# The three products of a split GEMM in another order: by moving operand, by alternating token tiles, and with every second column held

## The chip, the cores and the metric

The kernel runs on one core of a Trainium2 chip. The metric is device time in microseconds. Three executions of the kernel before took 2286.51, 2287.70 and 2287.71 us; the median is 2287.7 us.

## The reference, cut to what matters

Two transformer-like blocks are computed over 256 tokens with model width 2048, all in float32: a block with latent attention and a gated delta rule side by side, then a feed-forward part, and a second block (a gated MLP with a spatial mix). The three GEMMs that the change touches are these:

```python
# first block, feed-forward (D = 2048, D_FF = 5632)
h = _rmsnorm(x, norm_ffn[l]) * (1.0 + sc_f) + sh_f
gate, up = jnp.split(h @ w_gate_up[l], 2, axis=-1)      # FFN in
x = x + gt_f * ((jax.nn.silu(gate) * up) @ w_down[l])   # down
...
# second block (D_INNER = 4096): the last GEMM
x = x + (y * jax.nn.silu(gate)) @ w_out
return _rmsnorm(x, final_norm)
```

## The kernel before, in words

**Split GEMM.** Every float32 operand of a large GEMM is kept as two parts, a high part rounded to TensorE's fp32r format and a low part that holds the rest. A product is the sum of three: high by high, high by low and low by high. Activations lie transposed in SBUF, the contraction on the partitions and 256 tokens along the free axis, in pairs of tiles: `HTh`/`HTl` (the normed inputs), `R2h`/`R2l` (8 contraction tiles, among others the product `y` of the second block) and `aTh`/`aTl` (the FFN's hidden activations, called "ff"). Weights arrive as 1 MB pieces in `RAW`. ScalarE casts half a piece into `WH` (L1481), and VectorE subtracts to get `WL` (L1928).

**Jobs, halves and products.** A `Job` is one GEMM of 256 tokens by 512 output columns. It has `nkt` contraction tiles of 128. `Schedule` writes the order of all work out by hand, and each engine's program follows the same list of steps. The step "half" takes up to two contraction tiles. For a job of side "tok" it goes over each contraction tile `kt`, then over the two token tiles `tt`, and issues three matmuls. Each holds 128 token columns of the activation as the stationary operand and moves 512 weight columns. They accumulate into the token tile's own PSUM bank, and the last one of the half raises the semaphore "half". The order is high by high (L1201), activation high by weight low (L1202), activation low by weight high (L1203). For a job of side "ch" the weight is held and 256 token columns are moved (L1213 to L1215), and for the small job "sm" 80 columns are held (L1206 to L1208).

**Which jobs.** "gate" and "up" read `HTh`/`HTl` under the name "h2": 11 jobs each, `nkt` 16. "down" reads `aTh`/`aTl`: 12 jobs in three parts, `nkt` 16, 16 and 12, four jobs to a part. "wout" reads `R2h`/`R2l` under the name `("y", n)`: 16 jobs, `nkt` 8. The first gate job and the last job of each of the two blocks are run by blocks: one token tile at a time.

**Turning the hidden activations.** The step "hl" transposes the finished activations, which have tokens on the partitions. For each of the 11 chunks of "ff" there are two groups of four 128x128 transposes (`four`, L1122) into one of banks 4 to 7. Transpose q writes 128 adjacent columns, token tile q % 2 of contraction tile q // 2. Then ScalarE copies the bank to `aTh` (L1670) and VectorE subtracts into `aTl` (L2265). These groups stand in TensorE's stream between halves. TensorE waits for the weights only at the beginning of a half, on the semaphore "lo" of L1928.

Of the kernel before, what the change touches and what calls it, by code (L numbers as in the profile page):

```python
# [11 lines left out]
P = 128  # L12
T = 256
# [1094 lines left out]
    return L.aTh, L.aTl, 0  # L1108


def pe_program(e, L, S, sch):
    W = Waits(e, S)
    bank, ident, ones = L.bank, L.ident, L.ones
# [6 lines left out]
    def four(dst, src):  # L1120
        for i, s in enumerate(src):
            t = e.transpose(dst[:, i * P:(i + 1) * P], s, ident)  # L1122
        return t

    for step in sch.steps:
# [9 lines left out]
        elif kind == "mod":  # L1135
            ci, q = args[:2]
            if q is None:
                n, i = (4 if ci == 1 else 5), args[2]
# [36 lines left out]
        elif kind == "half":  # L1175
            hid, where = args[:2]
            tiles = args[2:] or (0, 1)
# [15 lines left out]
            for k in range(nk):  # L1193
                kt = t0 + k
                first, last = kt == 0, kt == j.nkt - 1
                ah, al = xh[:, x0 + kt, :], xl[:, x0 + kt, :]
                if j.side == "tok":
                    for tt in tiles:
                        o = b[tt][:, 0:j.n]
                        s = slice(tt * P, tt * P + P)  # L1200
                        e.matmul(o, ah[:, s], hi[:, k, :], start=first, stop=False)  # L1201
                        e.matmul(o, ah[:, s], lo[:, k, :], start=False, stop=False)  # L1202
                        i = e.matmul(o, al[:, s], hi[:, k, :], start=False, stop=last)  # L1203
                elif j.n == 80:
                    o = b[0][0:80, 0:T]
                    e.matmul(o, hi[:, k, :], ah, start=first, stop=False)  # L1206
                    e.matmul(o, hi[:, k, :], al, start=False, stop=False)
                    i = e.matmul(o, lo[:, k, :], ah, start=False, stop=last)  # L1208
                else:
                    for cb in range(j.n // P):  # L1210
                        o = b[cb // 2][:, (cb % 2) * T:(cb % 2) * T + T]
                        s = slice(cb * P, cb * P + P)
                        e.matmul(o, hi[:, k, s], ah, start=first and cb % 2 == 0, stop=False, skip_group_check=True)  # L1213
                        e.matmul(o, hi[:, k, s], al, start=False, stop=False, skip_group_check=True)  # L1214
                        i = e.matmul(o, lo[:, k, s], ah, start=False, stop=last, skip_group_check=True)  # L1215
# [26 lines left out]
        elif kind == "kp":  # L1242
            W.wait_ge("kp_dup", 2)
            take(6)
            bk = bank[6]
            for bb in range(2):
                i = e.transpose(bk[:, 64 + P * bb:64 + P * bb + P], L.KP[:, bb, :], ident)
            i.then_inc(S["kp_t"], 1)
            held[6] = [("kpt", 4)]

        elif kind == "qpt":
            W.wait_ge("rope", 24)
            for g in range(2):
                take(4 + g)
                four(bank[4 + g], [L.QP[:, q % 2, (2 * g + q // 2) * P:(2 * g + q // 2 + 1) * P] for q in range(4)]
                     ).then_inc(S["qp_t"], 1)
                held[4 + g] = [("qpt", g + 1)]

        elif kind == "att":
            i, = args  # L1260
            if i >= 3:
                h = i - 3
                p, bk = L.PT[h % 2], bank[7]
                W.wait_ge("pt", h + 1)
                W.wait_ge("vm_a", 2)
                W.wait_ge("vm_d", 2)
                take(7)
                e.matmul(bk[:, 0:P], L.VM[:, 0, h * P:(h + 1) * P], p[:, 0:P], start=True, stop=True)
                e.matmul(bk[:, P:T], L.VM[:, 0, h * P:(h + 1) * P], p[:, P:2 * P], start=True, stop=False)
                e.matmul(bk[:, P:T], L.VM[:, 1, h * P:(h + 1) * P], p[:, 2 * P:3 * P], start=False, stop=True  # L1270
                         ).then_inc(S["att_o"], 1)
                held[7] = [("att_lo", h + 1)]
            if 2 <= i < NH + 2:
                h = i - 2
                W.wait_ge("prn", 2 * h + 2)
                take(6)
                four(bank[6], [L.PR[h % 2][:, q * P:(q + 1) * P] for q in range(3)]).then_inc(S["p_t"], 1)
                held[6] = [("pt", h + 1)]
            if i < NH:
                h = i  # L1280
                bk = bank[4 + h % 2]
                W.wait_ge("qpt", 2)
                W.wait_ge("kpt", 4)
                W.wait_ge("qk_a", 4)
                W.wait_ge("qk_d", 4)
                take(4 + h % 2)
                for blk, c0, n in ((0, 0, P), (1, P, T)):
                    q = slice(blk * P, blk * P + P)
                    o = bk[:, c0:c0 + n]
                    e.matmul(o, L.qT[:, h, q], L.kT[:, h, 0:n], start=True, stop=False, skip_group_check=True)  # L1290
                    t = e.matmul(o, L.QPT[:, h // 2, q], L.KPT[h % 2][:, 0:n], start=False, stop=True, skip_group_check=True)
                t.then_inc(S["sc"], 1)
                held[4 + h % 2] = [("pexp", 2 * h + 2)]

        elif kind == "nat":
            n, = args
            cv = L.CV[n % 2]
            W.wait_ge("cv_s", n + 1)
            for bb in range(2):
                take(4 + bb)  # L1300
                four(bank[4 + bb], [cv[:, i * T + bb * P:i * T + bb * P + P] for i in range(4)]).then_inc(S["nat_t"], 1)
                held[4 + bb] = [("nat_c", 2 * n + bb + 1)]

        elif kind == "cell":
            pe_cell(e, L, S, W, held, args)

        elif kind == "og_t":
            tt, g = args
            i = 2 * tt + g
            o = L.NAT["q"][:, tt, 4 * g:4 * g + 4, :]  # L1310
            W.wait_ge("og_z", i + 1)
            take(4 + i)
            four(bank[4 + i], [o[:, h, :] for h in range(4)]).then_inc(S["og_t"], 1)
            held[4 + i] = [("og_lo", i + 1)]

        elif kind == "hl":
            name, c, g, num = args
            src = L.MX[c % 2] if name == "mix" else L.AN if name == "ff" else L.YN
            if name == "mix":
                W.wait_ge("mx", 4 * c + 4)  # L1320
            elif name == "ff":
                W.wait_ge("an", 2 * c + 2)
            else:
                W.wait_ge("yn", 2 * c + 2)
            n = 4 + (num - 1) % 4
            take(n)
            four(bank[n], [src[:, q % 2, (2 * g + q // 2) * P:(2 * g + q // 2 + 1) * P] for q in range(4)]
                 ).then_inc(S["hl_t"], 1)
            held[n] = [("hl_lo", num)]

        elif kind == "gt":
            name, c, ci, n = args
            W.wait_ge("ga_sum", ci - 7)
            take(n)
            e.matmul(bank[n], ones, L.GA[:, ci % 2, 0, :], start=True, stop=True).then_inc(S["mod_t"], 1)
            held[n] = [("gt", ci - 15)]

        elif kind == "turn_t":
            t, bb, g = args
            tile = 2 * (t - 2) + bb  # L1340
            if t == 2:
                W.wait_ge("turn_d", 4 * bb + g + 1)
            elif g < 2:
                W.wait_ge("turn_d", 8 + 2 * bb + g + 1)
            else:
                W.wait_ge("turn_x", 2 * bb + g - 1)
            take(4 + g)
            src = L.XS if t == 2 else L.X
            four(bank[4 + g], [src[:, bb, (4 * g + q) * P:(4 * g + q + 1) * P] for q in range(4)]).then_inc(S["turn_t"], 1)
            held[4 + g] = [("t2_m" if t == 2 else "t3_lo", 16 * bb + 4 * g + 4)]  # L1350

        elif kind == "wt":
            h, _ = args
            W.wait_ge("ws_in", 16)
            take(4 + h)
            four(bank[4 + h], [L.WS[:, 4 * h + i, :] for i in range(4)]).then_inc(S["ws_t"], 1)
            held[4 + h] = [("wt", 2 * h + 2)]

        elif kind == "sv":
            g, bb = args  # L1360
            W.wait_ge("wt", 2 * (g // 4) + 2)
            W.wait_ge("gv_r", 2 * g + 2)
            take(6 + bb)
            e.matmul(bank[6 + bb], L.WT[:, bb, g, :], L.VN[:, bb, 512 * g:512 * g + 512], start=True, stop=True  # L1364
                     ).then_inc(S["sv"], 1)
            held[6 + bb] = [("gm", 2 * g + bb + 1)]
# [1343 lines left out]
```

## Time and profile before

| | |
|---|---|
| median of three executions | 2287.7 us |
| the profiled execution, first to last instruction | 2286.8 us |
| TensorE matmul busy | 2232.1 us, 98% |
| TensorE weight load busy | 1854.1 us, 81% |
| VectorE busy | 1505.7 us, 66% |
| ScalarE busy | 1009.3 us, 44% |
| mean granted TensorE clock | 0.996 |

The profile is one execution on the chip. It gives its span of 2286.8 us. No time of that same execution outside the span is recorded; the three timed executions lie 0.3 us below to 0.9 us above the span. Matmuls are pipelined, so their busy times overlap: a 512-column matmul shows 0.39 us, while the next starts 0.23 us after it. The start-to-start distance, not the busy time, is what one matmul costs. PE is TensorE's matmul side, PEld its weight load, DVE is VectorE, ACT is ScalarE, POOL is GpSimd. L and a number is a line of the kernel before.

### The profile page before, as it was taken

How to read it: one execution, taken by the hardware profiler on the slowest of the kernel's cores; microseconds unless marked ns; L12 is line 12 of the kernel's file. 1: busy time of each engine (PE TensorE's matmuls, PEld its weight loads, DVE VectorE, ACT ScalarE, POOL GpSimd, SP SyncE). 2: the span in 40 equal slices, each digit the busy share in tenths (PEclk: the TensorE clock that was granted, in tenths of full speed). 3: DMA queues.
4: the chain of work that ended last, by engine and by line, in shares of the span. 5: the costliest groups of instructions: out<-in, count | busy, mean ns of one | idle time of the engine just before them, and what ended most of it. 6: DMA issues, size and time to landing. Idle time of an engine off the chain costs nothing.

```text
span 2286.8 us, 26935 instructions
## 1 busy us (share of the span) xinstructions
PE 2232.1 (98%) x10767; PEld 1854.1 (81%) x10767; DVE 1505.7 (66%) x1927; ACT 1009.3 (44%) x1270; POOL 24.5 (1%) x28
## 2 busy tenths in 40 slices
PE   5999999999999999999999999999999999999998
PEld 3678998888887888888888888887888888888886
DVE  5888998887759767665544555566555555555556
ACT  4345454333444464443344434456444444434344
POOL 0000000000000000000000000000000000000000
PEclk9999999999999999999999999999999999999999
DMA  9966867585678867765555555555555555555553
GB/s 361 381 241 203 274 222 258 190 284 184 239 276 297 287 238 276 279 236 191 198 187 187 183 200 193 194 194 185 200 185 190 187 190 193 184 189 194 195 188 130
DMA packets 276445, 506.75 MB, mean 222 GB/s; under 512 B 24032, under 2 KB 38112, under 8 KB 275296
## 3 DMA queue, kind: packets, MB, share of 16 engines
q1 hardware_dynamic: 276320, 505.03, 64.2%
q8 instruction: 85, 1.39, 0.2%
q14 instruction: 40, 0.33, 0.0%
HBM read 502.51 MB, written 2.49 MB: 221 GB/s over the span
## 4 chain that ended last, share of the span: by engine, by line
PE 86%; DVE 7%; DMA 3%; ACT 2%; issue 2%; SPq 1%; POOL 0%; DVEq 0%; ACTq 0%
PE bank L1201 26%; PE bank L1203 26%; PE bank L1202 26%; DVE WL L1928 2%; PE bank L1392 2%; DVE GA L1909 2%; PE bank L1122 1%; PE bank L1213 1%; PE bank L1215 1%; PE bank L1214 1%; DMA RAW<-in_w_o_dram 1%; ACT WH L1481 1%; DMA RAW<-in_w_in_dram 1%; PE bank L1149 1%; PE bank L1364 1%
## 5 line engine op out<-in xcount | busy, mean ns | idle before, releaser
L1928 DVE TENSOR_TENSOR WL<-RAW,WH 128x1024 fp32r<-128x1024 f32 (+1 forms) x714 | 864.5, 1218 | 609.8 <-ACT WH L1481 602.7
L1481 ACT CAST WH<-RAW 128x1024 fp32r<-128x1024 f32 (+1 forms) x714 | 742.7, 1047 | 902.1 <-PE bank L1203 734.8
L1201 PE MATMUL bank<-WH,HTh 128*128 128x512 f32 x1936 | 768.7, 397 | 7.5 <-DVE WL L1928 6.9
L1203 PE MATMUL bank<-WH,HTl 128*128 128x512 f32 x1936 | 754.4, 390 | 0.0
L1202 PE MATMUL bank<-WL,HTh 128*128 128x512 f32 x1936 | 754.0, 389 | 0.0
L1201 PEld LDWEIGHTS bank<-WH,HTh 128*128 128x128 f32 x1936 | 363.6, 188 | 88.7 <-DVE WL L1928 11.3
L1202 PEld LDWEIGHTS bank<-WL,HTh 128*128 128x128 f32 x1936 | 363.8, 188 | 77.1 <-issue 4.3
L1203 PEld LDWEIGHTS bank<-WH,HTl 128*128 128x128 f32 x1936 | 363.4, 188 | 76.5
L1909 DVE SCALAR_TENSOR_TENSOR GA<-RAW,ST,GA 128x512 f32<-128x512 f32 x264 | 181.2, 746 | 13.9 <-DMA RAW<-in_w_ada_dram 7.6
L1201 PE MATMUL bank<-WH,R2h 128*128 128x512 f32 x408 | 164.2, 403 | 3.2 <-DVE WL L1928 3.2
L1202 PE MATMUL bank<-WL,R2h 128*128 128x512 f32 x408 | 160.0, 392 | 0.0
L1203 PE MATMUL bank<-WH,R2l 128*128 128x512 f32 x408 | 160.0, 392 | 0.0
L1201 PE MATMUL bank<-WH,aTh 128*128 128x512 f32 x344 | 134.1, 390 | 0.0
L1203 PE MATMUL bank<-WH,aTl 128*128 128x512 f32 x344 | 133.9, 389 | 0.0
L1202 PE MATMUL bank<-WL,aTh 128*128 128x512 f32 x344 | 133.8, 389 | 0.0
L1213 PE MATMUL bank<-HTh,WH 128*128 128x256 f32 x384 | 113.1, 294 | 2.5 <-DVE WL L1928 2.4
L1214 PE MATMUL bank<-HTl,WH 128*128 128x256 f32 x384 | 109.2, 284 | 0.0
L1215 PE MATMUL bank<-HTh,WL 128*128 128x256 f32 x384 | 109.2, 284 | 0.0
L1201 PEld LDWEIGHTS bank<-WH,R2h 128*128 128x128 f32 x408 | 77.3, 189 | 21.2 <-DVE WL L1928 3.8
L1202 PEld LDWEIGHTS bank<-WL,R2h 128*128 128x128 f32 x408 | 77.4, 190 | 17.2 <-issue 1.7
L1203 PEld LDWEIGHTS bank<-WH,R2l 128*128 128x128 f32 x408 | 77.3, 189 | 16.4
L1213 PEld LDWEIGHTS bank<-HTh,WH 128*128 128x128 f32 x384 | 74.2, 193 | 4.1 <-DVE WL L1928 3.4
(273 smaller groups left out, 1753.8 us busy)
## 6 DMA issues: line engine op xcount, KB each, us to landing
RAW<-in_a_w_in_dram SPq DMA_DIRECT2D x96, 1024.0 KB, 5.0
RAW<-in_w_gate_up_dram SPq DMA_DIRECT2D x88, 1024.0 KB, 4.9
RAW<-in_w_ada_dram SPq DMA_DIRECT2D x80, 1024.0 KB, 5.2
RAW<-in_w_in_dram SPq DMA_DIRECT2D x63, 1024.0 KB, 4.8
RAW<-in_w_down_dram SPq DMA_DIRECT2D x44, 1024.0 KB, 5.0
RAW<-in_a_w_out_dram SPq DMA_DIRECT2D x32, 1024.0 KB, 5.0
A<-in_w_ada_dram SPq DMA_DIRECT2D x16, 1024.0 KB, 11.9
RAW<-in_w_o_dram SPq DMA_DIRECT2D x16, 1024.0 KB, 5.1
```

What stands on the lines that cost most here:

```text
L1122: t = e.transpose(dst[:, i * P:(i + 1) * P], s, ident)
L1149: i = e.matmul(b, L.CB[:, t, :], rv[:, t, :], start=False, stop=t == 3)
L1201: e.matmul(o, ah[:, s], hi[:, k, :], start=first, stop=False)
L1202: e.matmul(o, ah[:, s], lo[:, k, :], start=False, stop=False)
L1203: i = e.matmul(o, al[:, s], hi[:, k, :], start=False, stop=last)
L1213: e.matmul(o, hi[:, k, s], ah, start=first and cb % 2 == 0, stop=False, skip_group_check=True)
L1214: e.matmul(o, hi[:, k, s], al, start=False, stop=False, skip_group_check=True)
L1215: i = e.matmul(o, lo[:, k, s], ah, start=False, stop=last, skip_group_check=True)
L1392: i = e.matmul(dst[:, h, :], left[:, h, :], right[:, h, :], start=True, stop=True)
L1481: e.copy(hi, rv).then_inc(S["hi"], 1)
L1909: e.scalar_tensor_tensor(out=g, in0=rv[:, t, :], scalar=col, in1=g, op0=ALU.mult, op1=ALU.add).then_inc(S["ga_dve"], 1)
L1928: e.tensor_tensor(lo, rv, hi.bitcast(F32), ALU.subtract).then_inc(S["lo"], 1)
```

## The change

Three stages issue their products otherwise; their number and sizes stay.

- "gate" and "up" (h2): the order in a token tile becomes high by high, low activation by high weight, high activation by low weight. The first two move the same `WH` columns.
- "wout" (y), where both token tiles are run together: the loop over the products is now outside the loop over the token tiles. Each matmul writes to the other bank than the one before, and two matmuls in a row move the same columns.
- "down" (ff): a token tile's 128 stationary columns are every second one of the 256 (a step of two float32) in place of 128 adjacent ones. So that these columns hold the same tokens as before, the transposes that turn "ff" write their 128 columns to every second place of half a bank. The transposes of "mix" and "y" write where they wrote.

```diff
+def token_tile(x, row, tt):
+    if x == "ff":
+        return row.rearrange("p (c t) -> p t c", t=2)[:, tt, :]
+    return row[:, tt * P:tt * P + P]
...
-                if j.side == "tok":
+                if j.x[0] == "y" and len(tiles) == 2:
+                    for n in range(3):
+                        for tt in tiles:
+                            a, w = (ah, ah, al)[n][:, tt * P:tt * P + P], (hi, lo, hi)[n][:, k, :]
+                            i = e.matmul(b[tt], a, w, start=first and n == 0, stop=last and n == 2)
+                elif j.x == "h2":
+                    for tt in tiles:
+                        s = slice(tt * P, tt * P + P)
+                        e.matmul(b[tt], ah[:, s], hi[:, k, :], start=first, stop=False)
+                        e.matmul(b[tt], al[:, s], hi[:, k, :], start=False, stop=False)
+                        i = e.matmul(b[tt], ah[:, s], lo[:, k, :], start=False, stop=last)
+                elif j.side == "tok":
                     for tt in tiles:
                         o = b[tt][:, 0:j.n]
-                        s = slice(tt * P, tt * P + P)
-                        e.matmul(o, ah[:, s], hi[:, k, :], start=first, stop=False)
-                        e.matmul(o, ah[:, s], lo[:, k, :], start=False, stop=False)
-                        i = e.matmul(o, al[:, s], hi[:, k, :], start=False, stop=last)
+                        ht, lt = token_tile(j.x[0], ah, tt), token_tile(j.x[0], al, tt)
+                        e.matmul(o, ht, hi[:, k, :], start=first, stop=False)
+                        e.matmul(o, ht, lo[:, k, :], start=False, stop=False)
+                        i = e.matmul(o, lt, hi[:, k, :], start=False, stop=last)
...
             take(n)
-            four(bank[n], [src[:, q % 2, (2 * g + q // 2) * P:(2 * g + q // 2 + 1) * P] for q in range(4)]
-                 ).then_inc(S["hl_t"], 1)
+            for q in range(4):
+                dst = token_tile(name, bank[n][:, q // 2 * T:q // 2 * T + T], q % 2)
+                t = e.transpose(dst, src[:, q % 2, (2 * g + q // 2) * P:(2 * g + q // 2 + 1) * P], ident)
+            t.then_inc(S["hl_t"], 1)
             held[n] = [("hl_lo", num)]
```

## Rows read from the trace of the kernel before

**Rows 1.** The page: busy time, share, count; the core's span and granted TensorE clock.

```profile
PE 2232.1 (98%) x10767; PEld 1854.1 (81%) x10767; DVE 1505.7 (66%) x1927; ACT 1009.3 (44%) x1270; POOL 24.5 (1%) x28
...
core 0: 2286.8 us, clock 0.996
```

**Rows 2.** The page: the chain that ended last, share of the span by engine.

```profile
PE 86%; DVE 7%; DMA 3%; ACT 2%; issue 2%; SPq 1%; POOL 0%; DVEq 0%; ACTq 0%
```

**Rows 3.** Busy time by stretch: FFN, second block, first down part, one wout part.

```profile
core 0: us, PE busy (x) PEld busy (x) DVE busy (x) ACT busy (x) POOL busy (x), PEclk, DMA share, GB/s
720.00:1550.00 830.00, 826.68 (x3692) 680.92 (x3691) 504.24 (x532) 370.67 (x440) 3.19 (x4) 1.00 0.63 218
1021.90:1108.90 87.00, 87.00 (x385) 72.08 (x384) 46.97 (x44) 34.65 (x34) 0.00 (x0) 1.00 0.58 194
...
1580.00:2287.00 707.00, 698.64 (x3083) 571.79 (x3081) 391.17 (x408) 295.75 (x327) 2.54 (x3) 1.00 0.56 187
1848.10:1893.40 45.30, 45.30 (x198) 36.77 (x197) 25.90 (x26) 17.79 (x18) 0.00 (x0) 1.00 0.57 193
```

**Rows 4.** Who waited for whom, 900 to 1520 us: total, times, longest.

```profile
ACT WH L1481 <- PE bank L1203: 293.3, 182, 2.6
...
PEld bank L1201 <- DVE WL L1928: 0.2, 1, 0.2
```

**Rows 5.** One of three alike lines in the first down part, matmul and load.

```profile
L1201 PE MATMUL bank<-WH,aTh 128*128 128x512 f32 x128 | 49.8, 389 | 0.0
...
L1202 PEld LDWEIGHTS bank<-WL,aTh 128*128 128x128 f32 x128 | 24.0, 188 | 5.0
```

**Rows 6.** Gate and up, 1109.0 to 1286.9 us: one of three alike lines, and the transposes.

```profile
L1201 PE MATMUL bank<-WH,HTh 128*128 128x512 f32 x256 | 100.4, 392 | 0.0
...
L1122 PE MATMUL bank<-CST,A 128*128 128x128 f32 x32 | 4.8, 271 | 0.0
```

**Rows 7.** One wout part, 1848.1 to 1893.4 us: one of three alike lines, and L1364.

```profile
L1201 PE MATMUL bank<-WH,R2h 128*128 128x512 f32 x64 | 25.7, 402 | 0.0
...
L1364 PE MATMUL bank<-A 128*128 128x512 f32 x4 | 2.0, 590 | 0.0
```

**Rows 8.** Timeline of matmuls in down: start us, us.

```profile
1029.85 0.39 PE L1203 MATMUL bank<-WH,aTl 128*128 128x512 f32 x1
1030.08 0.39 PE L1201 MATMUL bank<-WH,aTh 128*128 128x512 f32 x1
1030.30 0.39 PE L1202 MATMUL bank<-WL,aTh 128*128 128x512 f32 x1
1030.53 0.39 PE L1203 MATMUL bank<-WH,aTl 128*128 128x512 f32 x1
1030.76 0.39 PE L1201 MATMUL bank<-WH,aTh 128*128 128x512 f32 x1
```

**Rows 9.** Timeline of two matmuls of a narrow job (256 columns moved).

```profile
106.36 0.28 PE L1214 MATMUL bank<-HTl,WH 128*128 128x256 f32 x1
106.48 0.28 PE L1215 MATMUL bank<-HTh,WL 128*128 128x256 f32 x1
```

**Rows 10.** Timeline of TensorE around one group of four transposes, matmuls then loads.

```profile
1269.62 0.60 PE L1122 MATMUL bank<-CST,A 128*128 128x128 f32 x4
...
1270.29 0.39 PE L1202 MATMUL bank<-WL,HTh 128*128 128x512 f32 x1
...
1269.95 0.19 PEld L1201 LDWEIGHTS bank<-WH,HTh 128*128 128x128 f32 x1
1270.06 0.19 PEld L1202 LDWEIGHTS bank<-WL,HTh 128*128 128x128 f32 x1
```

**Rows 11.** The copy of the transposed groups out of PSUM: duration, first and last start.

```profile
L1670 ACT CAST aTh<-bank x22: 587/587/587, 868.2 to 1493.9; 128x512 fp32r<-128x512 f32 x22
```

**Rows 12.** The chain, 1800 to 1900 us: one group of transposes, two bias matmuls.

```profile
1808.27 0.86 PE bank L1364 x2
...
1830.94 0.44 PE bank L1122 x4
```

## The prediction

> **What bounds the kernel.** I read the page first. TensorE is busy for 2232.1 of 2286.8 us and its clock is granted in full nearly throughout [rows 1]. The chain that ended last is 86% TensorE [rows 2]. [...] The waits say the same from the other side. Between 900 and 1520 us ScalarE waited 293.3 us in total for TensorE to give weight buffers back, while TensorE's wait for VectorE's weights was 0.2 us, once [rows 4]. The other engines and the transfers have slack, and the three changed stages cost what TensorE's own stream costs. So the question is one of start-to-start distances.
>
> **The price of one product.** In the first down part there are three lines of 128, 384 matmuls, in 87.0 us [rows 3, 5], which makes 0.2266 us each. The gate and up stretch has three lines of 256, 768 matmuls, and 32 transposes in 177.9 us [rows 6]. A group of four transposes takes 0.44 us [rows 12], so the eight take 3.5, and (177.9 - 3.5) / 768 = 0.2271 us. The wout part has three lines of 64, 192 matmuls, and four records of L1364 in 45.3 us [rows 3, 7]. Two of those take 0.86 us [rows 12], so (45.3 - 1.72) / 192 = 0.2270 us. One price, about 0.227 us, holds in all three stages. The operand tile, the bank and what fills in between don't show in it.
>
> **What each order would have to change.** A matmul can differ from the one before in three ways: in what is held, in what is moved, and in the bank. The old order already contains nearly all the mixtures. L1201 to L1202 keeps the stationary columns and the bank and moves others. L1202 to L1203 changes stationary and moved columns and keeps the bank. L1203 to the next L1201 changes the bank, and half the time (from token tile 0 to tile 1 of the same contraction tile) moves the same WH columns again. In the timeline all steps are 0.22 or 0.23 us [rows 8]: 1029.85 to 1030.08, to 1030.30, to 1030.53, to 1030.76. Of the two L1203-to-L1201 steps there (0.23 and 0.23), one shares its moved columns and one doesn't, since token tiles alternate.
>
> **FFN in.** 22 jobs x 16 tiles x 2 token tiles x 3 = 2112 matmuls keep their number. The new pair high-high then low-high changes what is held, shares what is moved and stays in the bank. That mixture doesn't occur in the rows, but each of its three properties does, at no difference. Nothing is waited for that wasn't: the weights' low part is awaited at the start of the half in both kernels, so using it last gives no head start. Likewise the last matmul of a half still raises the one semaphore. From below, a gain, see the first rival. I take 0.
>
> **Last GEMM.** 15 jobs x 8 x 6 = 720 matmuls; the job run by blocks keeps the old order. All the new steps change bank, as L1203 to L1201 does already [rows 8]. Token tile 0's bank is completed two matmuls later than before (position 5 of 6 in its last contraction tile, in place of 3), but its reader waits for the half's end in both kernels. I take 0, and the reader's start doesn't move.
>
> **Down, the held columns.** 44 contraction tiles x 4 jobs x 2 x 3 = 1056 matmuls hold every second column. No load in this trace steps, so I bound it. Two loads in a row start 0.11 us apart (1269.95 and 1270.06 [rows 10]); that is what a load of 128 adjacent columns takes from the loader. There are as many loads as matmuls, 10767 of each [rows 1], and a narrow product, with its load of 128 columns and 256 moved, comes every 0.12 us [rows 9]. So some 0.01 us must be added to a load where it sets the pace. In down the pace is 0.227, and the load lies beside the matmul before it: 0.227 - 0.12 = 0.107 us of cover per matmul. If the step costs the load nothing, the sum is 0. If it halves the loader's rate, 0.22 + 0.01 = 0.23 us, 0 to 0.003 more, times 1056 = 0 to 3.2 us. A gain is excluded by the same rows: a faster load can't shorten a pace that loads don't set. I take 0, since even the doubled load is covered.
>
> [...]
>
> **Down, the transposes.** The copy out of PSUM runs 22 times for aTh [rows 11], so 22 groups or 88 transposes write to every second place. A group costs TensorE 0.44 us [rows 12]; the rows agree: from 1269.62 to 1270.29 is 0.67 us for four transposes and one product, less 0.227 is 0.44 [rows 10]. In all 22 x 0.44 = 9.7 us, 0.11 us for each transpose, while 128 columns of a wide product pass in 0.227 / 4 = 0.057 us. So a transpose writes its 128 columns at half the rate per column that wide products reach. If a stepped write runs at half of the wide products' rate, it still keeps up with a transpose, and the cost is 0. If it halves the transpose's own rate, the 88 cost 9.7 us more. A gain is excluded; the places written are no fewer. I take 0, by the first comparison. ScalarE's copy starts up to 0.44 us later in the bad case. That is covered: ScalarE is busy 34.65 of 87 us there [rows 3], and down reads the tile steps later. The copies themselves read the whole bank in order as before.
>
> [...]
>
> **Sum.** 0 + 0 + 0 + 0 against the profiled span of 2286.8 us, and against the timed median of 2287.7, 0.9 above that span. The span would stay at 2286.8, and my figure for the time is 2287.6 us, within the three timed runs. 0.2% of it, 4.6 us, is about what a measurement of this kernel can tell from no change.
>
> **Rival 1, the moved columns are reused (faster).** Something in the 0.227 us might be paid for switching the moved columns in one bank. 256 moved columns cost 0.12 us and 512 cost 0.227, a difference of 0.107 for 256 more; so of 0.227, 0.013 is not proportional to the columns [rows 9]. If a product that moves the same columns as its neighbour saved that, h2 would gain one per token tile, 704 x 0.013 = 9.2 us, and the last GEMM two more per contraction tile, 15 x 8 x 2 x 0.013 = 3.1 us. Time: 2275. Against it: down already has one such step in six at no shorter distance. The mixture new in h2 keeps it alive. Chance 7%.
>
> **Rival 2, the stepped PSUM writes (slower).** Place: the 88 transposes. Price at a halved rate: 9.7 us, time 2297.3. It decides from 0.05 us a transpose, or 4.6 us in all. For it: TensorE has no spare time there. Against it: the transpose's slack per column, above. Chance 11%.
>
> **Rival 3, the stepped load outgrows its cover (slower).** It decides once a load takes more than 0.11 + 0.107 us. At three times the present time, 0.33 + 0.01 = 0.34 us a product, 0.113 x 1056 = 119 us, time 2407. For it: no stepped load was seen, at any price. Against it: the load must become more than twice as slow before a single product shows it; doubled, it ends at 2290.8 and is no more than the forecast's own band. Chance 5%.
>
> **The forecast** is that the three edits are real in the stream and change no distance. Chance 77%, within 2283.0 and 2292.2 (0.2% to either side).
>
> **Range and chances.** The forecast's own band with rival 2 makes 88%; rivals 1 and 3 stay outside. Hence 2283 to 2298 us. Faster by over 0.2%: 7%. Within 0.2%: 77%. Slower by over 0.2%: 11 + 5 = 16%.
>
> **What would show it.** Right: in the changed kernel 384 matmuls of the first down part still fill 87 us, steps of 0.227 us in gate, up and wout, four transposes of ff in 0.44 us, the loads of down at 0.188 us busy [rows 5], ScalarE's waits for TensorE unchanged near 293 us. Wrong by rival 1: steps after the second product of h2, or every second step of wout, shorter than 0.22. By rival 2: groups of ff near 0.9 us while those of y stay at 0.44. By rival 3: loads of down well above 0.188 us and gaps between matmuls in down alone. A wrong prediction would most likely be one of a mixture that the old order didn't contain.

## The result, and the profile after

The changed kernel takes 2294.82 us (median of 6, 2293.36 to 2297.01) against 2287.7 us (median of 6, 2286.51 to 2289.43). The ratio is 1.003 with a 95% interval of 1.002 to 1.004: slower by some 7 us. The profiled span went from 2286.8 to 2293.5 us, 6.7 us more. One execution in all that follows, 4585.66 us in the run of the narrow jobs at step 2, was in a slow state and enters no ratio.

Busy time by stretch of the changed kernel, for the stretches of [rows 3]: FFN, first and second down part, second block, one wout part. The columns are those of [rows 3].

```profile
720.00:1550.00 830.00, 827.43 (x3665) 681.93 (x3664) 500.53 (x521) 366.86 (x432) 1.11 (x2) 1.00 0.64 218
1021.60:1111.20 89.60, 89.60 (x386) 74.11 (x385) 47.00 (x44) 34.64 (x34) 0.00 (x0) 1.00 0.57 188
1289.10:1378.70 89.60, 89.60 (x385) 74.12 (x385) 47.01 (x44) 34.63 (x34) 0.00 (x0) 1.00 0.57 188
1580.00:2287.00 707.00, 705.27 (x3112) 577.19 (x3110) 395.98 (x410) 298.05 (x329) 1.62 (x2) 1.00 0.57 188
1854.70:1900.00 45.30, 45.30 (x197) 36.79 (x196) 25.91 (x26) 17.86 (x18) 0.00 (x0) 1.00 0.57 191
```

The wout part still takes 45.3 us. The down part takes 89.6 us in place of 87.0, for the same 384 matmuls at the same granted clock, 1.00. That is 2.6 us or 6.8 ns a matmul.

By line in the first down part (busy us, mean ns of one):

```profile
L1219 PE MATMUL bank<-WH,aTh 128*128 128x512 f32 x128 | 50.4, 394 | 0.0
...
L1220 PEld LDWEIGHTS bank<-WL,aTh 128*128 128x128 f32 x128 | 24.7, 193 | 5.2
```

Against [rows 5] the load is busy 193 ns in place of 188, a mere 5 ns more, and no idle time stands before the matmuls. The timeline of the matmuls (start us, us) shows where the time is:

```profile
1030.46 0.39 PE L1221 MATMUL bank<-WH,aTl 128*128 128x512 f32 x1
1030.69 0.39 PE L1219 MATMUL bank<-WH,aTh 128*128 128x512 f32 x1
1030.93 0.39 PE L1220 MATMUL bank<-WL,aTh 128*128 128x512 f32 x1
1031.16 0.39 PE L1221 MATMUL bank<-WH,aTl 128*128 128x512 f32 x1
1031.39 0.39 PE L1219 MATMUL bank<-WH,aTh 128*128 128x512 f32 x1
```

Four steps make 0.93 us, where those of [rows 8] make 0.91. Over the whole part a product takes 89.6 / 384 = 0.2333 us against 87.0 / 384 = 0.2266. It is a small amount on every matmul, not a stall anywhere. All 1056 matmuls of down, at some 0.0067 us each, make 7.0 us: the whole change.

The other two stages and the transposes, first by line in gate and up (1111.2 to 1289.1 us, again 177.9 us for 768 matmuls and 32 transposes), then the chain of waits around a group of ff:

```profile
L1212 PE MATMUL bank<-WH,HTh 128*128 128x512 f32 x256 | 100.4, 392 | 0.0
...
L1347 PE MATMUL bank<-CST,A 128*128 128x128 f32 x32 | 4.8, 271 | 0.0
```

```profile
1272.02 0.44 PE bank L1347 x4
```

The four stepped transposes take 0.44 us as before [rows 12], and gate and up take what they took [rows 6].

### The profile page after: what moved, and what is told of

The parts are those of the page before. It is cut to its first block, busy times and chain, and to the rows that moved or that the text cites. A ratio compares the mean times of both kernels' runs of the same rounds, so it can differ in the third digit from the quotient of the medians.

```text
span 2293.5 us, 26935 instructions
## 1 busy us (share of the span) xinstructions
PE 2238.9 (98%) x10767; PEld 1859.1 (81%) x10767; DVE 1506.2 (66%) x1927; ACT 1011.3 (44%) x1270; POOL 24.5 (1%) x28
## 4 chain that ended last, share of the span: by engine, by line
PE 84%; DVE 8%; DMA 3%; ACT 2%; issue 2%; SPq 0%; POOL 0%; DVEq 0%; ACTq 0%
PE bank L1219 16%; PE bank L1221 16%; PE bank L1220 16%; PE bank L1208 7%; PE bank L1212 7%; PE bank L1214 7%; PE bank L1213 7%; DVE WL L1948 3%; PE bank L1412 2%; DVE GA L1929 1%; DMA RAW<-in_w_o_dram 1%; ACT WH L1501 1%; PE bank L1156 1%; PE bank L1231 1%; PE bank L1347 1%
## 5 line engine op out<-in xcount | busy, mean ns | idle before, releaser
L1221 PEld LDWEIGHTS bank<-WH,aTl 128*128 128x128 f32 x344 | 66.6, 194 | 13.8
```

The lines of the kernel that those rows point to most:

```text
L1221: i = e.matmul(o, lt, hi[:, k, :], start=False, stop=last)
```

## The experiments

The theory after the result (A): only the held columns of down cost, each load at a step adding a fixed amount to its product. Rivals: the orders cost part of it (D), the stepped PSUM writes do (C), the loader's rate halved (B).

**The parts alone.** The first kernel has both orders and adjacent columns in down and its transposes:

```diff
 def token_tile(x, row, tt):
-    if x == "ff":
+    if False:
```

> Keeps the two reorderings (gate and up by moving operand, wout by alternating token tiles) and puts down and its transposes back to adjacent columns. Theory A (all of the change lies in the held columns of down): 2287.7 us, within 0.1% of the kernel before, and 0.227 us a product in gate, up, wout and down. Rival D (the reorderings cost part of it): up to 7 us more, 2294 us, with steps above 0.227 us in gate and up or in wout.

Measured 2287.72 us, ratio 1.0001 (0.9992 to 1.001). Busy time by stretch, for the first down part, gate and up, and a wout part:

```profile
1021.00:1108.10 87.10, 87.10 (x386) 72.13 (x385) 46.98 (x44) 34.65 (x34) 0.00 (x0) 1.00 0.58 194
1108.10:1286.00 177.90, 177.90 (x801) 147.27 (x800) 91.33 (x84) 74.09 (x78) 0.00 (x0) 1.00 0.58 189
1847.20:1892.50 45.30, 45.30 (x197) 36.80 (x196) 25.90 (x26) 17.79 (x18) 0.00 (x0) 1.00 0.58 191
```

The two orders are free, in each stage by itself. D falls.

The second kernel is the one before with the held columns alone changed, as the lines here show; the third is the one before with the written columns alone.

```diff
+def held_tile(x, rows, k, tt):
+    row = rows[:, k, :]
+    if x[0] == "ff":
+        return row.rearrange("p (c t) -> p t c", t=2)[:, tt, :]
+    return row[:, tt * P:tt * P + P]
...
-                        s = slice(tt * P, tt * P + P)
-                        e.matmul(o, ah[:, s], hi[:, k, :], start=first, stop=False)
...
+                        ht, lt = held_tile(j.x, xh, x0 + kt, tt), held_tile(j.x, xl, x0 + kt, tt)
+                        e.matmul(o, ht, hi[:, k, :], start=first, stop=False)
...
```

> The kernel before, with the held columns of down taken at every second place and nothing else changed. The transposes still write adjacent columns, so down's rows come out under other tokens. Theory A: 1056 products at 0.2333 in place of 0.2267 us, 7.0 us more, 2294.7 us. Rival C (the stepped write of the transposes, or what it does to the tile read later, costs it): 2287.7 us, no change.

> The kernel before, with the 88 transposes of ff writing to every second column and nothing else changed. Down still holds adjacent columns, so its rows come out under other tokens. Theory A: 2287.7 us, and four transposes still in 0.44 us. Rival C: up to 7 us more, with groups of ff above 0.44 us or products of down above 0.227 us.

Held alone: 2295.1 us, ratio 1.0032 (1.0019 to 1.0044), and the down part again fills 89.60 us (busy time by stretch):

```profile
1021.60:1111.20 89.60, 89.60 (x385) 74.12 (x385) 47.07 (x45) 34.59 (x34) 0.00 (x0) 1.00 0.56 189
```

Written alone: 2287.93 us, ratio 0.9997 (0.9988 to 1.0006); the chain has its groups at the old price.

```profile
1134.97 0.44 PE bank L1347 x4
```

So the held columns carry all of it, and C falls.

**Is it the load's rate?** Every fourth and every third column are held, from two neighbouring contraction tiles (here and below, the remarks after # are not in the kernels):

```diff
+    if x[0] == "ff":
+        two = rows[:, k // 2 * 2:k // 2 * 2 + 2, :].rearrange("p k t -> p (k t)")
+        return two.rearrange("p (c t) -> p t c", t=4)[:, 2 * tt + k % 2, :]     # step 4
...
+        o = 2 * tt + k % 2
+        return two[:, o:o + 3 * P - 2:3]                                        # step 3
```

> The kernel before, with the held columns of down taken at every fourth place of two neighbouring contraction tiles (512 places), nothing else changed; down's sums are of other numbers. Theory A, the form in which any step adds the same amount to a product: 0.2333 us a product, 7.0 us more, 2294.7 us. [...]

> The kernel before, with the held columns of down taken at every third place of two neighbouring contraction tiles, nothing else changed; down's sums are of other numbers. Measured so far: loads of 0.188 us busy and products of 0.2267 us at step 1, 0.193 and 0.2333 at step 2, 0.309 and 0.235 at step 4. [...]

Step 4: 2296.04 us, ratio 1.0037 (1.0023 to 1.0051). Step 3: 2296.55 us, ratio 1.0033 (1.002 to 1.0046). Loads by line in the first down part, step 4 and then step 3:

```profile
L1211 PEld LDWEIGHTS bank<-WL,aTh 128*128 128x128 f32 x128 | 39.6, 310 | 0.0
```

```profile
L1212 PEld LDWEIGHTS bank<-WL,aTh 128*128 128x128 f32 x128 | 32.3, 253 | 0.0
```

The load is busy 188, 193, 253 and 310 ns at steps 1 to 4. Up to step 2 its own time hardly grows, then by 60 and 57 ns a step. But the product hardly follows: the step-4 part, 1023.9 to 1114.1 us, is 90.2 us or 0.235 each, and the step-3 part, 1020.5 to 1110.6 us, is 90.1 us or 0.2346 each, a little more than the 0.2333 at step 2. A load 117 ns longer than at step 2 adds 0.002 us. So my prediction's cover was there, and the 6.67 ns are something else. Nor do they double with the stretch of memory that a load spans, which is twice as long at step 4: there they are 8.4 ns (0.2350 for 0.2266). B falls: with a load at a quarter of its rate a product would take some 0.44 us, by an estimate from the 0.11 us between two loads in [rows 10].

The next two kernels hold stepped weights in the narrow conv jobs, in which a product takes 0.12 us [rows 9], hardly more than the 0.11 us of a load [rows 10]. The second takes every fourth column.

```diff
-                        s = slice(cb * P, cb * P + P)
+                        s = slice(cb * P, cb * P + P) if j.name != "conv" else slice(cb // 2 * T + cb % 2, cb // 2 * T + T, 2)
...
+                        s = slice(cb * P, cb * P + P) if j.name != "conv" else slice(cb, j.n, 4)
```

> The kernel before, with down as it was, and in the six conv jobs (weights held, 256 token columns moved, 1152 products at 0.120 us) the 128 held weight columns taken at every second place; the conv channels are permuted by it. Theory A (a stepped load adds a fixed 6.67 ns to a product, however wide): 0.1267 us a product, 1152 x 0.00667 = 7.7 us if TensorE set the pace throughout there, 5 to 8 us more in all. Rival P (the stepped load takes reads from the moved columns, so its price follows their number): 0.1233 us, 2 to 4 us more. Rival B (the load's rate is halved and was just covered in down): 0.22 to 0.23 us a product, some 120 us more.

> As the run before, with every fourth of the 512 weight columns held in the conv jobs (conv channels permuted). At step 4 the load in down was busy 0.12 us longer than at step 1. [...] Rival (only the busy time of the load is drawn longer by the latency of the first or the last column, the rate is the same): 0.127 us a product, under 10 us more.

Step 2: 2288.76 us, ratio 0.9999 (0.9989 to 1.0009). Step 4: 2402.86 us in one execution, against 2288.52. Timelines of the two, start us, us:

```profile
300.07 0.28 PE L1215 MATMUL bank<-HTh,WL 128*128 128x256 f32 x1
300.19 0.28 PE L1213 MATMUL bank<-HTh,WH 128*128 128x256 f32 x1
300.31 0.28 PE L1214 MATMUL bank<-HTl,WH 128*128 128x256 f32 x1
```

```profile
321.76 0.40 PE L1213 MATMUL bank<-HTh,WH 128*128 128x256 f32 x1
322.00 0.40 PE L1214 MATMUL bank<-HTl,WH 128*128 128x256 f32 x1
322.23 0.40 PE L1215 MATMUL bank<-HTh,WL 128*128 128x256 f32 x1
```

Narrow products stay at 0.120 us with step 2, so A's "fixed amount, however wide" falls. P (0.1233) falls too. With step 4 they come every 0.233 us, 0.113 more; 1152 x 0.113 = 130 us, less what waits there absorb, against 114.3 us measured. The loads of that run start 0.233 us apart too (322.10, 322.33 and 322.56 us), each busy 0.33 us: there the load does set the pace, and the rival, 0.127 us, falls.

**No step at all.** The kernel before, with the held columns of down adjacent but beginning one place further, 1 to 128 and 127 to 254; down's rows are of shifted tokens:

```diff
+    if x[0] == "ff":
+        return row[:, 126 * tt + 1:126 * tt + 1 + P]
```

> [...] Theory A (only a step costs): 0.2267 us a product, 2287.7 us. [...]

2294.81 us, ratio 1.0027 (1.0016 to 1.0037): the whole price of the change with no stepped access in it, so A falls. By line in the part of 1021.3 to 1110.9 us:

```profile
L1210 PE MATMUL bank<-WL,aTh 128*128 128x512 f32 x128 | 50.7, 396 | 0.0
...
L1210 PEld LDWEIGHTS bank<-WL,aTh 128*128 128x128 f32 x128 | 24.3, 190 | 5.9
```

The load is busy 190 ns, hardly more than the 188 of the kernel before, and the part takes 89.6 us. This turned the question: what matters is where the columns lie. Two scans vary the start with the contraction tile, then two more kernels vary width, and starts in the narrow jobs.

```diff
+    if x == "h3" and both:
+        return row[:, 96 * tt + k:96 * tt + k + P]                              # adjacent
...
+        two = rows[:, k // 2 * 2:k // 2 * 2 + 2, :].rearrange("p k t -> p (k t)")
+        return two[:, P * tt + k:P * tt + k + 2 * P - 1:2]                      # step 2
```

> The kernel before, with adjacent held columns in the second block's 23 jobs of v2, u2 and g2 that run both token tiles together, beginning at column kt (0 to 15, the number of the contraction tile) for token tile 0 and at 96 + kt for token tile 1; their sums are of shifted tokens. The run with a start at column 1 cost 6.67 ns a product with no step at all, so a step alone isn't the cause. [...]

> The kernel before, with every second column held in the same jobs, taken from two neighbouring contraction tiles and beginning at column kt (token tile 0) or 128 + kt (token tile 1); their sums are of other numbers. [...] Rival X: the price depends on the start, 0.227 at some of them. Rival K (it has to do with where aTh and aTl lie, not with how they are read): 0.227 us at every start, 2287.7 us.

2301.0 and 2299.72 us in one execution each, against 2287.07. Averaged by contraction tile from the starts in the trace, the adjacent scan has 0.231 us or more at every tile, multiples of 4 and tile 0 too. No start of it has the old 0.227 us. (The starts at tile 0 are 0 and 96, not the 0 and 128 of the kernel before.) The step-2 scan has between 0.231 and 0.235, so X (0.227 at some starts) and K (0.227 at every start) fall. One place in the adjacent scan stands out and wasn't followed up: six steps in a row around the change from tile 7 to 8 take 0.25 to 0.27 us.

```diff
+                if j.x[0] == "ff" and len(tiles) == 2:
+                    widths, start, by = (((512,), 0, 1), ((512,), 0, 2), ((256, 256), 0, 1), ((256, 256), 0, 2),
+                                         ((384, 128), 0, 1), ((384, 128), 0, 2), ((512,), 1, 1), ((256, 256), 1, 1))[kt % 8]
...
+                        s = slice(cb * P, cb * P + P) if j.name != "conv" else slice(120 * cb + kt, 120 * cb + kt + P)
```

> The kernel before, with eight ways of issuing a product of down, one for each contraction tile modulo 8: 512 columns moved at once with held columns adjacent or at step 2, two times 256 moved with either, 384 and then 128 moved with either, and adjacent columns beginning at column 1, with 512 or two times 256 moved; the sums are of other tokens, token tile 1 begins at column 96. Theory R (the loads' price falls on the matmul beside them only if 512 columns are moved): 0.227 adjacent, 0.233 step 2 and 0.233 start 1 at 512; 0.120 in all three at 256; 384 in between. Rival T (what is held decides: activations cost it, weights as in the narrow jobs don't): 0.120 adjacent and 0.127 with step 2 or start 1 at 256, too.

> The kernel before, with adjacent weight columns held in the six conv jobs (256 token columns moved) beginning at 120 times the column block plus kt; the conv channels are shifted. Theory R: 0.120 us at every start, 2288 us. [...]

Pairs of 256-column matmuls in down, first with adjacent columns held, then, from 1025.59 on, at step 2:

```profile
1024.41 0.40 PE L1205 MATMUL bank<-WL,aTh 128*128 128x256 f32 x2
1024.64 0.40 PE L1205 MATMUL bank<-WH,aTl 128*128 128x256 f32 x2
...
1025.83 0.41 PE L1205 MATMUL bank<-WL,aTh 128*128 128x256 f32 x2
1026.07 0.40 PE L1205 MATMUL bank<-WH,aTl 128*128 128x256 f32 x2
```

A pair takes 0.23 to 0.24 us in both, 0.12 a matmul, with activations held. Averaged over its 22 contraction tiles from the starts in the trace, a pair of 256 takes 0.2362 us adjacent, 0.2392 at step 2 and 0.2347 beginning at column 1. T (0.127 a matmul) falls. Of R it stands that the full price isn't seen at 256 moved columns: nothing for the shifted start, 0.0015 us a matmul for the step. Its third part (384 in between) fails. A pair of 384 and 128 takes 0.278 us adjacent and 0.296 at step 2, 0.018 more; why was not followed up. The kernel as a whole took 2308.79 us, since two matmuls in place of one (0.2347 to 0.296 us a pair) cost more than the 512 columns in one piece (0.2267 us in the kernel before), and its own adjacent 512-column products, with starts 0 and 96, cost 0.235. The narrow jobs with shifted starts left the time at 2287.10 us against 2287.07, in one execution, so a shifted start is free there too.

**Where it lies.** In theory M the price follows the address of the held columns relative to that of the moved ones. One pair of starts for a whole job, then the buffers of the moved columns displaced as a whole.

```diff
+        if n and len(tiles) == 2:
+            s = starts[n - 1][tt]
+            return rows[:, k, s:s + P]                    # or, at step 2, from two tiles
...
+        self.at += 64                                     # or 512
         self.WH = self.place("WH", NHL * 1024, FR).rearrange("p (s w) -> p s w", s=NHL)
```

> The kernel before, with adjacent held columns in 23 jobs of v2, u2 and g2, each job with its own pair of starts for the two token tiles, the same for all its 16 contraction tiles: (0,128) as before, (0,0), (128,128), (0,96), (96,96), (64,64), (32,32), (16,16), (8,8), (4,4), (2,2), (1,1), (3,3), (127,127), (0,64), (64,128), (0,32), (32,96), (0,4), (0,1), (112,112), (124,124), (48,48); the sums are of other tokens. The scan by contraction tile cost 0.231 to 0.235 us at every start, multiples of 4 included. [...] Rival O (two loads in a row may not overlap in the columns they read): 0.233 us for equal starts, 0.2267 for (0,128) alone. Rival H (the disturbance is carried on from neighbours with another start, a constant start is free): 0.2267 us in all jobs with equal starts.

> As the run before with every second column held, from two neighbouring contraction tiles, starts by job (0,1) as in the change, (0,0), (1,1), (0,256), (256,256), (128,128), (0,128), (64,64), (32,32), (16,16), (8,8), (4,4), (2,2), (3,3), (0,64), (128,256), (192,192), (96,96), (240,240), (248,248), (252,252), (254,254), (255,255). Theory M: the price moves with the start in steps, 0.2311 us where the scan gave it (starts 10 to 13) and 0.2333 elsewhere, and perhaps 0.2267 at some start. [...]

2293.69 and 2299.01 us, one execution each, against 2287.61. Three jobs of the first, 24 steps each in the timeline, with starts (64,64), (32,32) and (0,96):

```profile
1691.73 0.39 PE L1212 MATMUL bank<-WL,HTh 128*128 128x512 f32 x1
...
1697.17 0.39 PE L1212 MATMUL bank<-WL,HTh 128*128 128x512 f32 x1
...
1713.79 0.39 PE L1213 MATMUL bank<-WH,HTl 128*128 128x512 f32 x1
...
1719.36 0.40 PE L1213 MATMUL bank<-WH,HTl 128*128 128x512 f32 x1
...
1651.64 0.39 PE L1213 MATMUL bank<-WH,HTl 128*128 128x512 f32 x1
...
1657.20 0.39 PE L1213 MATMUL bank<-WH,HTl 128*128 128x512 f32 x1
```

5.44, 5.57 and 5.56 us over 24 make 0.2267, 0.2321 and 0.2317. The other jobs, averaged in the same way: (0,128), (0,0), (128,128) and (64,64) 0.2267; (96,96) 0.2323 and (32,32) 0.2324; (48,48) 0.2290 and (112,112) 0.2289; (16,16), (8,8) and (4,4) between 0.2332 and 0.2333; (2,2) 0.2307; (1,1) 0.2324; (124,124) 0.2272; and (3,3) 0.2267. Starts 64 columns apart, 256 bytes, cost alike. O and H fall: equal starts are free at 0 and cost at 32.

The starts don't settle the price in every job, though. The job (127,127) follows (3,3) directly. These are its first 15 steps, the group of transposes that interrupts it, and 15 later steps:

```profile
1918.38 0.39 PE L1211 MATMUL bank<-WH,HTh 128*128 128x512 f32 x1
...
1921.78 0.39 PE L1211 MATMUL bank<-WH,HTh 128*128 128x512 f32 x1
...
1923.82 0.60 PE L1122 MATMUL bank<-CST,A 128*128 128x128 f32 x4
...
1930.29 0.40 PE L1211 MATMUL bank<-WH,HTh 128*128 128x512 f32 x1
...
1933.79 0.40 PE L1211 MATMUL bank<-WH,HTh 128*128 128x512 f32 x1
```

3.40 us before the interruption and 3.50 after it, so 0.2267 and 0.2333 us a product at the same starts. The job (0,4) goes the other way: 0.233 before and between its two interruptions, 0.2267 after the second. What came before therefore counts too, at some starts. The job (3,3) had no interruption, so its 0.2267 doesn't show that start 3 is free. The jobs with (4,4), (2,2) and (1,1) came out of theirs at the price that they had.

At step 2 no start is free over a whole job. The change's own pair (0,1) and (0,0), (1,1), (128,128), (0,256) all give 0.2333, the best (254 or 255) 0.2311. So where stepped columns begin moves the price by a third at most: from 6.7 ns above 0.2267 us to 4.4. The timeline of the job (254,254), 15 steps in 3.47 us:

```profile
2197.98 0.40 PE L1214 MATMUL bank<-WH,HTl 128*128 128x512 f32 x1
...
2201.45 0.40 PE L1214 MATMUL bank<-WH,HTl 128*128 128x512 f32 x1
```

> The kernel before with 64 unused bytes ahead of the weight buffers: WH, WL and all that lies behind them, aTh and aTl too, move by 64 B, while HTh, HTl, R2h and R2l stay. It computes the same. Theory M (relative address): products of gate, up, v2, u2, g2, wout, wo, the front and the projections rise above 0.2267 us, down stays at 0.2267; some 6800 wide products at 4 to 7 ns, 27 to 47 us more. Rival AH (the held columns' own address counts): only down rises, 4 to 7 us more. Rival AM (the moved columns' own address counts): all rise, 32 to 54 us more. Rival O or H: no change, 2287 us.

> As the run before with 512 unused bytes. Theory M with a period of 512 B or less: no change, 2287 us. With a longer period: as with 64 bytes. Rivals O and H: no change.

Displaced by 64 bytes, the kernel of before takes 2298.75 us in one execution, against 2287.61; by 512 bytes, 2288.11. Busy time by stretch with 64 bytes, for the first down part, gate and up, one wout part, and then with 512:

```profile
1024.30:1111.40 87.10, 87.10 (x386) 72.09 (x386) 46.99 (x44) 34.70 (x34) 0.00 (x0) 1.00 0.59 194
1111.40:1290.80 179.40, 179.40 (x801) 147.34 (x800) 91.35 (x84) 74.12 (x78) 0.00 (x0) 1.00 0.57 188
1855.50:1901.20 45.70, 45.70 (x198) 36.83 (x197) 25.91 (x26) 17.81 (x18) 0.00 (x0) 1.00 0.57 190
```

```profile
1108.80:1286.80 178.00, 178.00 (x802) 147.31 (x802) 91.36 (x84) 74.20 (x78) 0.00 (x0) 1.00 0.58 189
```

In down, held and moved columns moved together, and it stays at 87.1 us. In gate and up and in wout only the moved ones did, and (179.40 - 3.52) / 768 = 0.2290 us. That is the price that starts 48 and 112 had, and moving the weights up by 64 bytes is, modulo 256, what a start 48 columns (192 bytes) further does. So for adjacent columns the relative address of held and moved columns counts, with a period of 256 bytes over the starts tried, and neither one's own. AH and AM fall, and M's main claim stands. Its figure was too high (27 to 47 us against 11.1). This one distance costs 0.0023 us and not 0.004 to 0.007, which makes an estimated 15.6 us for its 6800 products; where the other 4.5 us went was not followed up.

## Why the prediction was wrong

- **What bounds the kernel, and the price of a product** held: 0.227 us in all stages but down, no new wait anywhere.
- **FFN in and last GEMM, 0 us** held: ratio 1.0001 with both orders alone, and Rival 1 (2275 us) fell with it. Sharing moved columns saves nothing.
- **The transposes, 0 us** held: 0.44 us a group, ratio 0.9997 alone. Rival 2 (2297.3 us) came close to the measured time by accident, and is refuted by its own row.
- **The held columns, 0 us, is the step that failed.** I wrote that "even the doubled load is covered". The load was covered, and it wasn't even doubled: 193 ns for 188. What I left out is that a covered load can still make the products come further apart. The term is 1056 x 0.0067 = 7.0 us in place of 0, and my upper end of 3.2 us for that edit was too low. That end was worked out from the loader alone, too. Shown is that the same loads and widths cost 0.2267 or up to 0.2333 us by where the held and moved columns lie, and 0.2311 to 0.2333 at step 2 wherever they begin; by what means, no run shows.
- **Rival 3** named the right place and the wrong mechanism: its threshold of 0.217 us a load was not reached. At step 4 it was, by a little: the loads of the narrow run start 0.233 us apart, and a product takes 0.235 us in down and 0.233 in place of 0.120 in the narrow run.
- **The range** of 2283 to 2298 us held the time, but only because rival 2's end was in it; "within 0.2%" at 77% was wrong. The tell-tale I named for rival 3, gaps between matmuls, could not have shown this: the matmuls themselves came further apart, without idle time.

What stays open is why the same held columns cost up to 0.0067 us at 512 moved columns and at most 0.0015 at 256, and whether the step of the change costs by its addresses or by being a step. Nor was it shown why the price at some starts depends on what came before.

## What to carry to other kernels

When a load is hidden beside a matmul, its own length is not its whole price: read the start-to-start distance of the matmuls, in nanoseconds, before and after any change to what is held or where it lies. Keep the held slice at a multiple of 256 bytes from the moved one and adjacent: 512-column products (operands in fp32r) then cost 0.2267 us here, and up to 0.2333 otherwise, 3% of a kernel bound by TensorE. Read that distance behind an interruption of the stream too, since at some starts it changed there. The two orders tried here, of the three products and of the token tiles, were free, and so may be chosen for other reasons.

## What the runs showed of the hardware

- The weight buffers and all behind them displaced by 64 bytes, with nothing else changed, cost this kernel 11.1 us in one execution, more than the change under study. By 512 bytes the difference was 0.5 us, which is within the spread of its executions.
- With the same starts (127,127) products came every 0.2267 us before a group of transposes and every 0.2333 after it.
- A load of 128 columns is busy 188, 193, 253 and 310 ns at steps 1 to 4 of float32. Step 2 leaves narrow products at 0.120 us, and at step 4 they come every 0.233 us.
- Four float32 transposes of 128 columns take 0.44 us, whether they write adjacent PSUM columns or every second one; 88 of them write so in the changed kernel. Wide accumulating matmuls with a stepped output weren't run.
